# Running sums of the forget gates: tiles and heads side by side as columns of the weight

**Trace summary.** How to read it: one execution, slowest core, us unless ns; L and a number is a source line. 1 busy time by engine, 2 the same in 40 slices (tenths; PEclk the granted TensorE clock), 3 DMA queues, 4 the chain that set the end, 5 groups by cost and what they waited for, 6 DMA issues and landing times.

```text
span 2734.6 us, 48908 instructions
## 1 busy us (share of the span) xinstructions
PE 2687.4 (98%) x20598; PEld 2593.4 (95%) x20598; DVE 1628.6 (60%) x3525; ACT 973.0 (36%) x1822; POOL 191.1 (7%) x351
## 2 busy tenths in 40 slices
PE   6999999999999999999999999999999999999997
PEld 5999999888999999999999999998889999999997
DVE  3667665665655477776577676275664445555423
ACT  4222225444322352223252223254453235322321
POOL 0011110110000001111101111001100000000000
PEclk9999999999999999999999999999999999999998
DMA  6444453343233224444424444234323222332322
GB/s 248 131 139 140 157 173 116 118 126 103 87 115 98 88 94 142 140 151 149 149 89 138 144 160 157 87 98 131 116 91 93 86 78 74 100 112 95 95 85 66
DMA packets 93882, 325.55 MB, mean 119 GB/s; under 512 B 13644, under 2 KB 16748, under 8 KB 93472
## 3 DMA queue, kind: packets, MB, share of 16 engines
q1 hardware_dynamic: 64048, 222.50, 25.5%
q0 software_dynamic: 29616, 99.93, 11.1%
HBM read 311.48 MB, written 11.55 MB: 118 GB/s over the span
## 4 chain that ended last, share of the span: by engine, by line
PE 92%; DVE 4%; ACT 2%; issue 1%; DMA 1%; SPq 0%; DVEq 0%; ACTq 0%
PE ps L726 85%; PE ps L1054 2%; PE ps L1100 2%; PE ps L1076 1%; PE ps L735 1%; DMA w_raw<-in_f 1%; ACT w_hi L1203 1%; DVE z L1752 1%; ACT sig L1541 0%; DVE w_lo L1598 0%; PE ps L771 0%; DVE sig L2195 0%; DVE next L1675 0%; DVE x_lo L1765 0%; DVE msum L2203 0%
## 5 line engine op out<-in xcount | busy, mean ns | idle before, releaser
L726 PE MATMUL ps<-x_hi,w_hi 128*128 128x290 f32 (+1 forms) x4256 | 957.5, 300 | 11.2 <-DVE x_lo L1765 5.3
L726 PE MATMUL ps<-x_lo,w_hi 128*128 128x288 f32 (+1 forms) x4256 | 941.0, 297 | 0.0
L726 PE MATMUL ps<-x_hi,w_lo 128*128 128x290 f32 (+1 forms) x4256 | 931.7, 295 | 0.0
L726 PEld LDWEIGHTS ps<-x_hi,w_hi 128*128 128x128 f32 x4256 | 688.9, 189 | 41.5 <-issue 28.1
L726 PEld LDWEIGHTS ps<-x_lo,w_hi 128*128 128x128 f32 x4256 | 694.7, 189 | 0.3
L726 PEld LDWEIGHTS ps<-x_hi,w_lo 128*128 128x128 f32 x4256 | 694.3, 189 | 0.0
L1598 DVE TENSOR_TENSOR w_lo<-w_raw,w_hi 128x1024 fp32r<-128x1024 f32 x386 | 469.8, 1222 | 176.7 <-ACT w_hi L1203 174.6
L1203 ACT CAST w_hi<-w_raw 128x1024 fp32r<-128x1024 f32 x386 | 393.4, 1047 | 70.2 <-DMA w_raw<-in_f 69.6
L726 PE MATMUL ps<-hid_hi,w_hi 128*128 128x288 f32 x1344 | 301.1, 295 | 0.0
L726 PE MATMUL ps<-hid_lo,w_hi 128*128 128x288 f32 x1344 | 299.4, 293 | 0.0
L726 PE MATMUL ps<-hid_hi,w_lo 128*128 128x288 f32 x1344 | 299.2, 294 | 0.0
(11 more groups left out here) (221 smaller groups left out, 2438.7 us busy)
## 6 DMA issues: line engine op xcount, KB each, us to landing
w_raw<-in_f SPq DMA_DIRECT2D x260, 512.0 KB, 3.6
ada_w<-in_ada POOLq DMA_DIRECT2D x256, 256.0 KB, 3.9
w_raw<-in_gate SPq DMA_DIRECT2D x64, 512.0 KB, 3.6
w_raw<-in_tri SPq DMA_DIRECT2D x42, 512.0 KB, 3.6
ada_first<-in_ada_first SPq DMA_DIRECT2D x4, 2048.0 KB, 18.1
w_raw<-in_wout SPq DMA_DIRECT2D x16, 512.0 KB, 3.6
c_half<-c_scratch POOLq DMA_DIRECT2D x11, 512.0 KB, 5.9
decay_s<-f_scratch POOLq DMA_DIRECT2D x16, 272.0 KB, 6.0
```

Of the source, the lines that this page charges most:

```text
L726: r = mm(ps[:, 2 * out + b, 0:width], w, xx[:, cols(b)], start=first and n == 0, stop=last and n == 2)
```

**Starting point.**

| | before |
|---|---|
| median of 3 runs | 2734.87 us (2732.95 to 2735.43) |
| profiled execution: own time | 2736.42 us |
| profiled execution: span in the trace | 2734.6 us |
| TensorE products busy (PE) | 2687.4 us, 98% |
| TensorE weight loads busy (PEld) | 2593.4 us, 95% |
| VectorE busy (DVE) | 1628.6 us, 60% |
| ScalarE busy (ACT) | 973.0 us, 36% |
| GpSimd busy (POOL) | 191.1 us, 7% |
| chain that ended last, shares of the span | PE 92%, DVE 4%, ACT 2%, issue 1%, DMA 1% |
| mean granted clock of TensorE | 0.996 of full speed |

**Task.**

```python
def fox_block(q, k, v, f_q, f_k, q_pos, k_pos):
    s = jnp.einsum('bqhd,bkhd->bhqk', q, k).astype(jnp.float32) * (HEAD_DIM ** -0.5)
    s = s + jnp.swapaxes(f_q, 1, 2)[..., :, None] - jnp.swapaxes(f_k, 1, 2)[..., None, :]
    mask = k_pos[None, :] <= q_pos[:, None]
    ...

# in the mixer
logf = jax.nn.log_sigmoid(fb.astype(jnp.float32) + b_forget.astype(jnp.float32))
# prompt
F = jnp.cumsum(logf, axis=1)
# new tokens behind a cache
F = jnp.cumsum(jnp.concatenate([b_logf.astype(jnp.float32), logf], axis=1), axis=1)
```

**Change tried.** The gates of the cached tokens, their sums over later tiles and the prompt's sums over earlier tiles are laid out with heads outside and tiles inside, and a new buffer holds the prompt's own gates in that layout. All heads and tiles of a region are then the columns of one weight (64 for the cache, 32 for the prompt), so one product with the triangle and one with the ones serve a region; with the new tokens' product that is 5 for a layer in place of 23. The result lies as (head, tile) on partitions and 128 tokens in the free dimension, in part of one PSUM bank; the wait for the rows of the third branch ahead of the products is gone. VectorE makes the sums over the later cached tiles ahead of the logits' arrival check, fills two blocks with zeros, and copies the prompt's gates to the new buffer. ScalarE's three copies go over more partitions and fewer elements. The sums go to three regions of memory with three transfers in place of one, and the rows of the new tokens are read back with four transfers a pair of heads in place of two.

```diff
+F_PROMPT, F_SAMPLE, F_CACHED = slice(0, 32), slice(32, 40), slice(64, 128)
...
-    f_rows = sa("f_rows", [B_HEADS, SEQ + SC], keep=False)
+    f_rows = sa("f_rows", [P, P], keep=False)
...
+    cache_f = sa("cache_f", [P, B_HEADS, 8])
+    later_f = sa("later_f", [P, B_HEADS, 8])
+    earlier_f = sa("earlier_f", [P, B_HEADS, 4])
+    own_f = sa("own_f", [P, B_HEADS, 4])
...
+    f_sum = ps[:, 4, P:2 * P]
...
             pe.wait_ge(f_sums_in.sem, f_sums_in.done(l, 0))
-            mm(ps[0:B_HEADS, 4, 128:128 + DEC], logf[0:DEC, 4, :], mask[0:DEC, TRI_LE, 0:DEC],
-               start=True, stop=True)
-            pe.wait_ge(vc_copied.sem, vc_copied.done(l, 0))
-            for t in range(4):
-                o = ps[0:B_HEADS, 7, t * P:(t + 1) * P]
-                mm(o, logf[:, t, :], mask[:, TRI_LE, :], start=True, stop=t == 0)
-                if t:
-                    mm(o, earlier_f[:, t, :], const[:, ONES, :], start=False, stop=True)
-            for t in range(8):
-                o = ps[0:B_HEADS, 5 + t // 4, (t % 4) * P:(t % 4 + 1) * P]
-                r = mm(o, cache_f[:, t, :], mask[:, TRI_GT, :], start=True, stop=t == 7)
-                if t < 7:
-                    r = mm(o, later_f[:, t, :], const[:, ONES, :], start=False, stop=True)
+            for rows, inside, outside, tri in (
+                    (F_CACHED, cache_f, later_f, TRI_GT), (F_PROMPT, own_f, earlier_f, TRI_LE)):
+                mm(f_sum[rows, :], inside[:, :, :].rearrange("p h t -> p (h t)"), mask[:, tri, :], start=True, stop=False)
+                mm(f_sum[rows, :], outside[:, :, :].rearrange("p h t -> p (h t)"), const[:, ONES, :],
+                   start=False, stop=True)
+            r = mm(f_sum[F_SAMPLE, 0:DEC], logf[0:DEC, 4, :], mask[0:DEC, TRI_LE, 0:DEC], start=True, stop=True)
             r.then_inc(f_sums.sem, 1)
...
-            nc.scalar.mul(f_rows[:, 0:SEQ], ps[0:B_HEADS, 7, :], -1.0)
-            copy(f_rows[:, SEQ:SEQ + PAST].rearrange("p (b n) -> p b n", b=2), ps[0:B_HEADS, 5:7, :])
-            nc.scalar.mul(f_rows[:, SEQ + PAST:SEQ + SC], ps[0:B_HEADS, 4, 128:128 + DEC], -1.0
-                          ).then_inc(f_rows_ready.sem, 1)
+            nc.scalar.mul(f_rows[F_PROMPT, :], f_sum[F_PROMPT, :], -1.0)
+            copy(f_rows[F_CACHED, :], f_sum[F_CACHED, :])
+            nc.scalar.mul(f_rows[F_SAMPLE, 0:DEC], f_sum[F_SAMPLE, 0:DEC], -1.0).then_inc(f_rows_ready.sem, 1)
...
             V.memset(fx[:, 0, :, :], 0.0)
+            V.memset(earlier_f[:, :, 0], 0.0)
+            V.memset(later_f[:, :, 7], 0.0)
+            V.tensor_copy(later_f[:, :, 6], cache_f[:, :, 7])
+            for t in range(5, -1, -1):
+                dve.drain()
+                V.tensor_tensor(later_f[:, :, t], later_f[:, :, t + 1], cache_f[:, :, t + 1], ALU.add)
             dve.drain()
             dve.wait_ge(logits_turned.sem, logits_turned.done(l, 0))
...
-            V.tensor_copy(earlier_f[:, 1, :], logf[:, 0, :])
-            V.tensor_copy(later_f[:, 6, :], cache_f[:, 7, :])
+            V.tensor_copy(own_f[:, :, :], logf[:, 0:4, :].rearrange("p t h -> p h t"))
+            V.tensor_copy(earlier_f[:, :, 1], logf[:, 0, :])
             for t in range(2, 4):
                 dve.drain()
-                V.tensor_tensor(earlier_f[:, t, :], earlier_f[:, t - 1, :], logf[:, t - 1, :], ALU.add)
-            for t in range(5, -1, -1):
-                dve.drain()
-                r = V.tensor_tensor(later_f[:, t, :], later_f[:, t + 1, :], cache_f[:, t + 1, :], ALU.add)
+                r = V.tensor_tensor(earlier_f[:, :, t], earlier_f[:, :, t - 1], logf[:, t - 1, :], ALU.add)
             r.then_inc(f_sums_in.sem, 1)
...
         def sample_decay_rows(l, b):
 
             for hh in (0, 1):
-                src = scratch[l:l + 1, b * 2 + hh:b * 2 + hh + 1, SEQ:SEQ + SC].rearrange("a h n -> (a h) n")
-                dma(decay_s[hh * HD:hh * HD + HD, :], src.rearrange("h n -> (h n)").partition_broadcast(HD), decay_s_in)
+                rows, g = slice(hh * HD, hh * HD + HD), b * 2 + hh
+                for src, c0, c1 in ((f_cached, 0, PAST), (f_sample, PAST, SC)):
+                    dma(decay_s[rows, c0:c1],
+                        src[l:l + 1, g:g + 1, :].rearrange("a h n -> (a h n)").partition_broadcast(HD), decay_s_in)
...
-            dma(scratch[l:l + 1, :, :].rearrange("a h n -> (a h) n"), f_rows[:, :], rows_out)
+            dma(f_prompt[l:l + 1, :, :].rearrange("a h (t n) -> (a h t) n", n=P), f_rows[F_PROMPT, :], rows_out)
+            dma(f_cached[l:l + 1, :, :].rearrange("a h (t n) -> (a h t) n", n=P), f_rows[F_CACHED, :], rows_out)
+            dma(f_sample[l:l + 1, :, :].rearrange("a h n -> (a h) n"), f_rows[F_SAMPLE, 0:DEC], rows_out)
...
-            pool.wait_ge(rows_out.sem, rows_out.done(l, 0))
-            decay_rows(l, 0, decay_p, 0, SEQ, decay_p_in)
+            pool.wait_ge(rows_out.sem, rows_out.done(l, 2))
+            decay_rows(l, 0)
```

More of the change, by code:

```diff
@@ L463, in build_program @@
     v_tok = sa("v_tok", [P, NT, P])
-    cache_f = sa("cache_f", [P, 8, B_HEADS])
-    later_f = sa("later_f", [P, 8, B_HEADS])
-    earlier_f = sa("earlier_f", [P, 4, B_HEADS])
+    cache_f = sa("cache_f", [P, B_HEADS, 8])
+    later_f = sa("later_f", [P, B_HEADS, 8])
+    earlier_f = sa("earlier_f", [P, B_HEADS, 4])
+    own_f = sa("own_f", [P, B_HEADS, 4])
     c_mix = sa("c_mix", [P, 2, TOK])
@@ L493, in build_program @@
     c_scratch = nc.dram_tensor("c_scratch", (2, D_MODEL), F32, kind="Internal").ap()
-    scratch = nc.dram_tensor("f_scratch", (DEPTH, B_HEADS, SEQ + SC), F32, kind="Internal").ap()
+    f_prompt = nc.dram_tensor("f_prompt", (DEPTH, B_HEADS, SEQ), F32, kind="Internal").ap()
+    f_cached = nc.dram_tensor("f_cached", (DEPTH, B_HEADS, PAST), F32, kind="Internal").ap()
+    f_sample = nc.dram_tensor("f_sample", (DEPTH, B_HEADS, DEC), F32, kind="Internal").ap()
     def two(ap):
@@ L582, in build_program @@
     first_cv_in = S("first_cv_in", 1, step=16)
-    decay_s_in = S("decay_s_in", B_PAIRS, step=32)
+    decay_s_in = S("decay_s_in", B_PAIRS, step=64)
     decay_p_in = S("decay_p_in", B_PAIRS, step=16)
-    rows_out = S("rows_out", 1, step=16)
+    rows_out = S("rows_out", 3, step=16)
     q_staged = S("q_staged", NP)
@@ L653, in mixer_inputs @@
             sp.dma_start(w_mix[:, :, :].rearrange("p g n -> p (g n)"), row_of("c_spatial", l)).then_inc(mix_in.sem, 16)
-            sp.dma_start(cache_f[:, :, :].rearrange("p t h -> p (t h)"), row_of("cache_f", l)).then_inc(mix_in.sem, 16)
+            sp.dma_start(cache_f[:, :, :].rearrange("p h t -> p (h t)"), row_of("cache_f", l)).then_inc(mix_in.sem, 16)
             sp.dma_start(b_forget[:, :], row_of("b_forget", l)).then_inc(mix_in.sem, 16)
@@ L2300, in strip_rows, with decay_rows @@
             dma(strip[:, :, :].rearrange("p a n -> p (a n)"), row_of("strip", l * A_PAIRS + a), strip_in)
-        def decay_rows(l, b, dst, c0, c1, signal):
-            src = scratch[l:l + 1, b * 2:b * 2 + 2, c0:c1].rearrange("a h n -> (a h) n")
-            dma(dst[:, :, :], src.partition_broadcast(P), signal)
+        def decay_rows(l, b):
+            src = f_prompt[l:l + 1, b * 2:b * 2 + 2, :].rearrange("a h n -> (a h) n")
+            dma(decay_p[:, :, :], src.partition_broadcast(P), decay_p_in)
         def sample_decay_rows(l, b):
             for hh in (0, 1):
-                src = scratch[l:l + 1, b * 2 + hh:b * 2 + hh + 1, SEQ:SEQ + SC].rearrange("a h n -> (a h) n")
-                dma(decay_s[hh * HD:hh * HD + HD, :], src.rearrange("h n -> (h n)").partition_broadcast(HD), decay_s_in)
+                rows, g = slice(hh * HD, hh * HD + HD), b * 2 + hh
+                for src, c0, c1 in ((f_cached, 0, PAST), (f_sample, PAST, SC)):
+                    dma(decay_s[rows, c0:c1],
+                        src[l:l + 1, g:g + 1, :].rearrange("a h n -> (a h n)").partition_broadcast(HD), decay_s_in)
         def mixer_outputs(l):
@@ L2351, in stage @@
             if after == "b":
-                decay_rows(l, st + 1, decay_p, 0, SEQ, decay_p_in)
+                decay_rows(l, st + 1)
             else:
@@ L2448, in layout @@
     g["c_bias"] = np.broadcast_to(cb, (DEPTH, 2, 2, HD, P)).transpose(0, 2, 3, 1, 4).reshape(DEPTH, P, 2 * P)
-    g["cache_f"] = f["cache_b_logf"][:, 0].reshape(DEPTH, 8, P, B_HEADS).transpose(0, 2, 1, 3).reshape(DEPTH, P, 64)
+    g["cache_f"] = f["cache_b_logf"][:, 0].reshape(DEPTH, 8, P, B_HEADS).transpose(0, 2, 3, 1).reshape(DEPTH, P, 64)
     g["c_spatial"] = f["c_spatial_w"].transpose(0, 3, 1, 2).reshape(DEPTH, P, C_GROUPS * P)
```

**Predicted.** TensorE was taken to bound the whole kernel, but VectorE's release of accumulator 0 the changed stretch. Removed and moved work gained nothing, additions cost 0.6 us: 2734.9 + 0.6 = 2735.5 us, between 2731.5 and 2741.0.

**Effect.** Run time stayed within half a per cent, up by 0.22%.

| | before | after |
|---|---|---|
| median | 2734.83 us (2732.95 to 2735.86, 13 runs) | 2741.05 us (2739.41 to 2742.16, 13 runs) |
| ratio to before | | 1.0022, 95% interval 1.0014 to 1.0029 |
| span of the profiled execution | 2734.6 us | 2740.1 us |
| TensorE products busy | 2687.4 us | 2683.9 us |
| mean granted clock | 0.996 | 0.993 |

The kernel became 6.2 us slower, although TensorE has less to do. The page of the changed kernel: busy time, and the shares of the chain that ended last.

The account below looks back on a forecast made before the run.

Parts of the forecast that it names:

- the removed products: Running sums before the next q projection: 10 records for 46 take 1.1 us; TensorE would only wait some 4 us instead.
- the 8 us saved: TensorE could go on some 4 us earlier a layer, 8 us in two, to 2727 us, but for VectorE's copy.
- moving the sums over later tiles: Six sums and their first copy, 1.38 and 0.16 us, run ahead of the gates on VectorE; nothing gained.
- the additions: Two small fills and a copy on VectorE before it releases accumulator 0: some 0.3 us a layer, 0.6 in two.
- the likeliest case: Whole kernel within 0.2% of before, at 2735.5 us, chance 0.80.
- strongest rival: TensorE idles some 4 us, then half speed for about 8 us: 4 us a layer, 2743 us; slower by over 0.2%: 0.12.
- the sum of 2735.5 us: Whole kernel: 2734.9 us before plus 0.6 us for VectorE's added fills and copy in two layers.
- the transfers and copies: ScalarE's shorter copies and earlier stores lie off VectorE's strand; added transfers have several us before the softmax reads them.

**Why the prediction was right about the path and missed the main cost.**

**What happened.** The kernel became 6.2 us slower (2741.05 against 2734.83 us) because TensorE, freed of 36 of the 46 records of the running sums in a layer, idled 4.00 and 4.28 us in front of the next projection, lost its clock, and ran the products behind the gap at a granted clock of 0.50 for some 4.5 and 5 us. That cost 2.05 and 2.29 us. With the gap filled by 18 useless products the clock stayed at 1.00 and the kernel took 2735.77 us, 2.35 above before on the same chip. Of what is left, VectorE's longer strand is 0.5 us and a loss behind the change, whose cause is open, about 1 us.

**Right: the removed products are not on the path.** The prediction held that the next projection begins when VectorE copies the v projection's shift and so gives the accumulator back, and that the 8 us saved would be spent waiting for that copy. TensorE's wait for it grew from 4.7 to 12.7 us, by 8.0 us. When VectorE took the v projection ahead of its other work, the same five products made the kernel 3.6 us faster than before; with the 23 products that new order changed nothing (2733.27 against 2733.42 us). So the two strands end together, and only both shortened give time back.

**Right: moving the sums over later tiles wins nothing, and the additions cost little on VectorE.** They ran earlier on the same engine in the same strand, which grew by 0.25 us in each layer; 0.3 had been forecast.

**Wrong: the likeliest case left out the clock.** The prediction took 2735.5 us, a change within 0.2%, as likeliest, gave slower by more than that only 12%, and named the falling clock as its strongest rival, at 2743 us. The time came out 0.22% above before, at the upper edge of the range given (2741.05 against 2741.0 us), and by that rival; that it lies so near the range is in part luck, since the sum of 2735.5 us has no term for it. The rival's mechanism was right; its size was too large by about two (4 us a layer, from 8 us at half speed, which no row showed; 2.05 and 2.29 us in 4.5 and 5 us were measured). The step that failed is that the sum put the cost of the idle TensorE at nothing: the prediction had the 4 us of waiting, looked only at the stretch of the change, where the clock is 1.00, and asked nowhere in the trace what an idle time of this length does. The kernel before shows it, 28 us from its start. TensorE's timeline there, and the stretch behind it:

```profile
27.93 0.58 PE L726 MATMUL ps<-x_hi,w_hi 128*128 128x288 f32 x1 [3.61 <-DVE x_lo L1765]
28.31 0.44 PE L726 MATMUL ps<-x_lo,w_hi 128*128 128x288 f32 x1
28.55 0.44 PE L726 MATMUL ps<-x_hi,w_lo 128*128 128x288 f32 x1
...
32.63 0.33 PE L726 MATMUL ps<-x_lo,w_hi 128*128 128x288 f32 x1
...
33.06 0.29 PE L726 MATMUL ps<-x_lo,w_hi 128*128 128x288 f32 x1
```

```profile
28.00:31.00 3.00, 3.00 (x13) 3.00 (x14) 3.00 (x7) 3.00 (x10) 0.00 (x0) 0.50 1.02 408
```

Idle for 3.61 us, then a granted clock of 0.50, with records of 0.44 us for 4.7 us (27.93 to 32.63), where they take 0.29 at the full level. An estimate from these rows: 4.7 us at half speed lose 2.35 us, twice that in two layers, and 2735.5 + 4.7 = 2740.2 us. The Trainium skill, page "TensorE: Matmul & The Clock Gate", section "HAM oscillation — how this bites in real kernels", describes a like chain, there with a wait for a DMA: a wait long enough drops the clock, and the work behind it starts slow. The traces here agree, at 0.50 behind 3.61, 4.00 and 4.28 us and 1.00 behind 1.30 and 1.44 us.

**Missed: about 1 us behind the change.** From the third branch to the end of the pairs all three kernels with the five products (the changed one, the one with the gap filled, and the one with the v projection taken earlier) lost 1.0 to 1.1 us in two layers. The prediction called the transfers and copies off the path; in the second layer the loss comes with a stall of VectorE of 0.43 us that has no releaser in the profile. Whether the transfers, the layout or the code's place causes it was not tried.

**What to carry to other kernels.**

Before taking work away from the busiest engine, find what its next instruction waits for: if another engine's strand ends at the same moment, the saved time becomes a wait, and the change pays only together with a shorter strand there. If the wait would be several microseconds long on TensorE, look in the trace at hand for an idle time of that length and read the granted clock and the products' durations behind it; a wait can cost more than the work that it replaces, and even useless products in it gave back 3.9 us here. Then shorten the other strand: the order of VectorE's work alone turned a loss of 6.2 us into a gain of 3.6 us.

**What the runs showed of the hardware.**

- The granted clock fell inside the gap already (0.75 in the mean of 4.30 us) and stayed at 0.50 for 4.47 and 4.96 us of products with hardly a pause (500.16 to 504.63 and 1844.52 to 1849.48), longer than the gaps of 4.00 and 4.28 us in front of them.
- The same wait did not always have the same price. Behind 3.61 or 3.62 us at the start of the span, the low level lasted 4.7 us of products in the kernel before (27.93 to 32.63), 6.1 us in the changed one (27.54 to 33.68) and 3.5 us in the one with the gap filled (27.96 to 31.48), where the first product still took 0.37 us and not 0.58.
- Before the first product of all TensorE idles for 12.71 us, and the rows read a clock of 1.00 there and behind it. Yet the products behind it took 0.69 us in the median, where the same shape takes 0.41 later in the kernel before: durations have to be read beside the clock.
- The spread of the runs goes only in part with the clock: among 13 runs of the changed kernel the fastest, 2739.41 us, had a mean clock of 0.996, and runs of 2741.89 and 2741.88 us had 0.993, but the slowest, 2742.16 us, had 0.994.
- An unsplit float32 product took little more time with more columns in its weight: from start to start 0.22 us with 8 columns in the kernel with 23 products, and 0.24 to 0.31 us with 32 and 64 columns in the changed one. What the change saved came from fewer products.
